# Merged branch of a hybrid streaming encoder step: the gated thirds of the second branch added by accumulating DMAs out of four buffers

### Which function is being tuned?

```python
def merge_and_mlp(h, ret_o, fox_o, ga, gb, w_ret_out, w_fox_out, w_o, norm2_g, w_ff1, w_ff2):
    m = jax.nn.sigmoid(ga) * (ret_o @ w_ret_out) + jax.nn.sigmoid(gb) * (fox_o @ w_fox_out)
    h = h + m @ w_o
    u = jax.nn.relu(rmsnorm(h, norm2_g) @ w_ff1)
    return h + (u * u) @ w_ff2
```

### Which lines change?

VectorE no longer adds the gated thirds. GpSimd issues for each third a DMA that reads the buffer and adds it to `merged_T` (`accum_op=ALU.add`) once VectorE has written the buffer. There are four buffers instead of two, and one semaphore for each; VectorE writes a buffer again when the DMA of four thirds before has landed, and ScalarE waits for the DMAs where it waited for the additions.

```diff
-        ("x_again", [P, 6 * 352], F32), ("h_square_sums", [P, TOUT], F32), ("gated", [P, 2, 352], F32)])
+        ("x_again", [P, 6 * 352], F32), ("h_square_sums", [P, TOUT], F32), ("gated", [P, 4, 352], F32)])
...
+    def m_slot(x):
+
+        return (x + 1) % 4
+
+    def added(b, count):
+
+        return sum(x % 4 == b for x in range(count))
...
-    m_ok = sem("merged_ready")
+    m_add = [sem(f"merged_added{i}") for i in range(4)]
...
+        for q in range(KC):
+            for j, (c, w) in enumerate(O3):
+                x = 3 * q + j
+                pool.wait_ge(bank_free, N_RET + x + 1)
+                pool.dma_start(mT[:, q, c:c + w], mtmp[:, m_slot(x), 0:w], accum_op=ALU.add).then_inc(m_add[x % 4], 16)
...
-            act.wait_ge(m_ok, 3 * KC - 2 + j)
+            for b in range(4):
+                act.wait_ge(m_add[b], 16 * added(b, 3 * KC - 2 + j))
...
-        def gated_add(n, m, w):
-
-            dve.wait_ge(bank_free, (n + 1).v)
-            nc.vector.tensor_tensor(m, m, mtmp[:, n.mod(2), 0:w], ALU.add).then_inc(m_ok, 1)
-
-        def gated(n, gate_count, slot, m, c, w, first, add=True):
+        def gated(n, gate_count, slot, m, c, w, first):
...
-            nc.vector.tensor_tensor(mtmp[:, n.mod(2), 0:w], z, gt, ALU.mult).then_inc(bank_free, 1)
-            if add:
-                gated_add(n, m, w)
+            x = n.first - N_RET
+            if x >= 4:
+                dve.wait_ge(m_add[x % 4], 16 * (x // 4))
+            nc.vector.tensor_tensor(mtmp[:, m_slot(x), 0:w], z, gt, ALU.mult).then_inc(bank_free, 1)
...
-        gated(At(N_RET), 9, 0, mT[:, 0, 0:O3[0][1]], *O3[0], False, add=False)
+        gated(At(N_RET), 9, 0, mT[:, 0, 0:O3[0][1]], *O3[0], False)
         resplit_lo(dve, 2, ret_rows, A_FOX, range(4, KC))
-        gated_add(At(N_RET), mT[:, 0, 0:O3[0][1]], O3[0][1])
```

### What did one profiled run look like?

How to read it: one execution, slowest core, us unless ns; L and a number is a source line. 1 busy time by engine, 2 the same in 40 slices (tenths; PEclk the granted TensorE clock), 3 DMA queues, 4 the chain that set the end, 5 groups by cost and what they waited for, 6 DMA issues and landing times.

```text
span 2096.6 us, 31211 instructions
## 1 busy us (share of the span) xinstructions
PE 2078.9 (99%) x12596; PEld 1976.1 (94%) x12596; DVE 1209.9 (58%) x2485; ACT 609.9 (29%) x1305; POOL 57.6 (3%) x102
## 2 busy tenths in 40 slices
PE   8999999999999999999999999999999999999998
PEld 7888888899999999999989999999999999999998
DVE  4474522276665676655665635686656657466563
ACT  5632200033333333331232314333322313123131
POOL 1000000000000000000000000000000000000000
PEclk9999999999999999999999999999999999999999
DMA  6222322433334244337344462101211112111112
GB/s 217 87 83 84 116 92 92 139 120 121 101 99 123 74 129 129 107 116 248 133 135 126 160 195 71 31 11 41 71 31 61 41 41 71 31 61 31 51 61 83
DMA packets 172892, 199.86 MB, mean 95 GB/s; under 512 B 9600, under 2 KB 142408, under 8 KB 172752
## 3 DMA queue, kind: packets, MB, share of 16 engines
q1 hardware_dynamic: 159392, 148.85, 23.1%
q0 software_dynamic: 13360, 49.05, 6.0%
HBM read 144.50 MB, written 53.37 MB: 94 GB/s over the span
## 4 chain that ended last, share of the span: by engine, by line
PE 94%; DVE 4%; ACT 1%; issue 1%; DMA 1%; SPq 0%; ACTq 0%; DVEq 0%
PE ps_dense L324 25%; PE ps_mlp L346 18%; PE ps_mlp L1288 11%; PE ps_mlp L1289 11%; PE ps_mlp L1290 11%; PE ps_mlp L324 4%; PE ps_out L1164 4%; PE ps_scores L1137 3%; PE ps_turn L1118 2%; PE ps_turn L1111 1%; PE ps_scores L1209 1%; PE ps_scores L1215 1%; PE ps_scores L1214 1%; DVE w_lo L311 1%; PE ps_turn L1116 0%
## 5 line engine op out<-in xcount | busy, mean ns | idle before, releaser
L324 PE MATMUL ps_dense<-act_hi,w_lo 128*128 128x352 f32 (+2 forms) x1152 | 380.7, 330 | 0.2 <-DVE act_lo L387 0.2
L324 PE MATMUL ps_dense<-act_hi,w_hi 128*128 128x352 f32 (+2 forms) x1152 | 380.5, 330 | 0.0
L324 PE MATMUL ps_dense<-act_lo,w_hi 128*128 128x352 f32 (+2 forms) x1152 | 378.8, 329 | 0.0
L1288 PE MATMUL ps_mlp<-u_hi,w_lo 128*128 128x352 f32 x768 | 248.9, 324 | 2.6 <-DVE w_lo L489 2.6
L1289 PE MATMUL ps_mlp<-u_lo,w_hi 128*128 128x352 f32 x768 | 247.1, 322 | 0.0
L1290 PE MATMUL ps_mlp<-u_hi,w_hi 128*128 128x352 f32 x768 | 246.9, 321 | 0.0
L324 PEld LDWEIGHTS ps_dense<-act_hi,w_hi 128*128 128x128 f32 x1152 | 216.8, 188 | 2.3 <-issue 1.6
L324 PEld LDWEIGHTS ps_dense<-act_lo,w_hi 128*128 128x128 f32 x1152 | 216.9, 188 | 1.8 <-issue 1.3
L324 PEld LDWEIGHTS ps_dense<-act_hi,w_lo 128*128 128x128 f32 x1152 | 216.8, 188 | 1.6 <-DVE act_lo L387 0.6
L484 ACT CAST w_hi<-w_raw 128x512 fp32r<-128x512 f32 x176 | 107.5, 620 | 338.9 <-PE ps_mlp L1290 321.2
L2225 DVE TENSOR_TENSOR y_T<-y_T,ps_mlp 128x352 f32<-128x352 f32 x192 | 99.3, 520 | 175.1 <-PE ps_mlp L1290 174.4
(11 more groups left out here) (353 smaller groups left out, 3937.0 us busy)
## 6 DMA issues: line engine op xcount, KB each, us to landing
w_raw<-in_w_in SPq DMA_DIRECT2D x65, 512.0 KB, 4.6
w_raw<-in_w_ff SPq DMA_DIRECT2D x64, 512.0 KB, 3.7
gates<-stage POOLq DMA_DIRECT2D x24, 528.0 KB, 3.3
stage<-gates SPq DMA_DIRECT2D x16, 528.0 KB, 3.7
negc_rows<-neg_cumsum SPq DMA_DIRECT2D x8, 792.0 KB, 7.1
rotated<-stage POOLq DMA_DIRECT2D x8, 536.0 KB, 3.0
fox_out_T<-fox_stage POOLq DMA_DIRECT2D x8, 528.0 KB, 4.7
ret_gate_T<-gates SPq DMA_DIRECT2D x8, 528.0 KB, 4.3
```

The source lines that it names most:

```text
L324: mm = nc.tensor.matmul(bank(n)[:, 0:w], lhs[:, k, m0:m0 + P], rhs[:, k, c:c + w], start=(x == 0), stop=(x == 3 * kc - 1))
L1288: nc.tensor.matmul(out, b[:, k, :], hi(k), start=(start and k == 0), stop=False)
```

### What were the times without the change?

| | |
|---|---|
| time, median of 3 runs (lowest to highest) | 2096.95 us (2095.17 to 2097.62) |
| profiled execution: its own time; its span | 2098.29 us; 2096.6 us |
| TensorE busy | 2078.9 us, 99% of the span |
| VectorE busy | 1209.9 us, 58% |
| ScalarE busy | 609.9 us, 29% |
| GpSimd busy | 57.6 us, 3% |
| chain that ended last: TensorE, VectorE | 94%, 4% |
| mean granted TensorE clock | 0.998 of full speed |

### What happened to the run time?

Change in run time: +0.47%.

The changed kernel takes 2104.93 us (median of 6 runs, 2102.98 to 2108.01); the kernel before, timed beside it, 2095.32 us (2093.88 to 2097.62). The ratio is 1.0047, 95% interval 1.0034 to 1.006: slower by 9.6 us.

What follows compares the result with a forecast made beforehand. TensorE, never stopping through the merge, was taken as the bound; only the turn counts. Handover growth 7.7 less 0.6 to spare gives 7.1 us waiting, plus one for the rest, on 2097: 2105 us, range 2101 to 2112.

Steps and rivals of the forecast that it cites:

- The saved additions bring nothing: In the merge, removing 24 VectorE additions of 0.53 us saves nothing: TensorE never stops and VectorE had idle time.
- The handover by DMA: At the turn, gated product to ScalarE's start takes 3.2 us by DMA: 2.7 to landing, 0.5 for releasing engines.
- Three in series: At the turn the last three additions form one chain before block 2; each grows 2.6 us, together 7.7 us.
- The time to spare: Early in the output projection, weight blocks 2 and 3 have 1.5 and 0.6 us to spare; 0.6 is deducted.
- The clock: After the pause, a lowered granted clock, sharing one us with a longer accumulate and loads on the same DMA engines.

### Why was the prediction right?

The main cause of the 9.6 us: at the turn from the retention projection to the output projection three additions stand one behind the other ahead of the split of weight block 2, and each took some 2.66 us longer as a DMA. That delayed block 2 by 8.0 us and let TensorE wait 5.91 us for it; matmuls at the lower clock behind that pause cost 2.65 us more. With only the last three thirds added by DMA the kernel took 2105.18 us, all of the loss; with the first 21 by DMA and the last three on VectorE 2095.75 us, none of it.

- **The saved additions bring nothing: right.** VectorE's busy time fell by 13.7 us, but TensorE was busy through the whole merge, and taking 21 of the 24 additions off VectorE left the time where it was (ratio 0.9996, 0.9987 to 1.0006).
- **The handover by DMA, forecast at 3.2 us: right.** It took 3.23, 3.28 and 3.40 us, against 0.64 us with an addition. The parts of the first one: 0.28 us until GpSimd's issue began, 2.80 us to the landing, 0.15 us until ScalarE began. The Trainium skill, in "DMA: Bandwidth & Descriptors", section "Anatomy of one DMA — SWDGE (gpsimd) path", fits one DMA issued by GpSimd to about 2.0 us and its bytes at 436 GB/s, an estimate of 2.4 us for 176 KB; the measured 2.80 to 2.86 us of this accumulating DMA within SBUF are a little more. Most of it in the fit is the fixed part, so making a third smaller would by that page help little; no run here shows that.
- **Three in series: right.** The growths add up to 8.0 us (forecast 7.7). With only the last third by DMA TensorE waited 1.20 and 0.59 us, not 5.9.
- **The time to spare: taken at the wrong block.** The forecast took 0.6 us off, what block 3 had to spare, and came to 7.1 us of waiting. It had read TensorE's start 0.16 us late: block 2 had 1.3 us to spare (split at 1279.43, wanted at 1280.72) and block 3 0.4 us (1284.16 and 1284.56). Block 3 came to no wait of its own, because the step ahead of it ran at the lower clock and took 6.5 us in place of 3.85: block 3 was split at 1289.32, and that step ended at about 1291.1. So it was block 2 that counted: 8.0 less 1.3 is 6.7 us. Measured were idle times of 0.34 us ahead of the first step and 5.91 us ahead of block 2, 6.6 us together with the 0.16 us that each leaves out, because a matmul starts before the one ahead of it has ended. With the pause filled by other matmuls, so that the clock stayed up, block 3 was late by 0.62 us; the forecast's choice of block 3 holds only then.
- **The clock: the term was too small.** The forecast put in one microsecond for a longer accumulate, contention or a lower clock. The clock alone cost 2.65 us: 0.50 of full speed after the pause of 5.9 us, until about 1290.1. The Trainium skill, in "TensorE: Matmul & The Clock Gate", section "What's actually happening", gives 1.2 and 2.4 GHz as the two levels, with the lower one for an idle array; the trace agrees, 0.50 and 1.00.
- **That 2105 us was hit so closely: luck.** The forecast was 8.1 us of loss, 7.1 of waiting and 1 for the rest; measured were 9.6 us between the medians, some 6.6 of waiting and 2.65 of the clock by the trace. But the forecast started from 2097 us, and beside the changed kernel the kernel before took 2095.32 us. A loss forecast 1.5 us too small and a start 1.6 us too high cancel in 2104.93 us.

What stays open: with the last three thirds by DMA and the others on VectorE, why GpSimd began its second issue 0.9 us later, and why only 10 matmuls ran slow behind the pause and not 18.

### What carries over to other kernels?

Work that one engine has time for is not worth moving unless it stands on the path, and what counts is the latency from its input to its consumer, not its busy time: an addition of 0.53 us, a handover of 0.64 us, became a handover of 3.3 us. Where a stage ends, count how many such handovers stand one behind the other ahead of the next thing TensorE wants, and set their sum against the time to spare there (1.3 us here), not against the length of the stage. A pause that is long enough for the clock to fall costs more than its own length, here 2.65 us on top of 5.91. Where the others are off the path, as with thirds 0 to 20, a DMA does the addition at no cost, but here at no gain either.

### What did the runs show of the hardware?

- Issuing an accumulating DMA of 176 KB kept GpSimd 0.857 us (median of 24), a plain store of 528 KB (`ret_out_T`) 0.53 us. Another plain store, of 512 KB (`x_T`), took 0.87 us an issue, so that the adding makes the issue long is not shown.
- To the landing it took 2.8 us at least, 3.9 us in the median and 8.4 us at most among the loads of the merge. Five 512 KB weight loads beside it took 9.0 us in the median, with 24 such DMAs and with 21; in the traces with no such DMA, or only late ones, they took 6.0, 6.7 and 7.5 us.
- Pauses of TensorE of 1.20 and 0.59 us left the granted clock at 1.00. After one of 5.91 us it was 0.50 for 18 matmuls of about 0.29 us each, and a matmul stream in the place of that pause kept it at 1.00. After one of 6.77 us only some 10 matmuls ran slow.
- In between it was not the same each time. The MLP has a pause of 2.5 to 2.7 us near 1420 in all six traces: in five the clock then fell to 0.50, and with only the last three thirds by DMA (2.65 us) it stayed at 1.00.
